# A decoder layer in one launch: expert blocks of 96 rows on TensorE column groups, row tiles pipelined into the router, the tail combined one tile ahead

## The diff under test

**Experts.** A block has 96 rows, three quarters of the array's columns. Each 96-row operand is held as three stationary operands of 32 columns, one for each of the column groups 0 to 2 (output partitions 0 to 95), which take the first three quarters of the output columns (`GW` = 384 of 512 in `gate_up`, 2 x 384 of 1024 in `down`). The last quarter is computed for the same rows, 32 rows at a time, on column group 3 (partitions 96 to 127). ACT copies gate and up out of PSUM before the transposes (three instead of two); silu and the product come after them, on transposed data. ACT copies 768 columns of the output and DVE the side columns in three pieces. Empty places hold an index out of bounds, for which gather and store move no row: POOL's queue now also stores the outputs, straight to the place (pair number) of a token's first or second expert. The store of expert n-3 follows the gather of expert n.

**Places.** The DVE chain that works out the places is shorter, POOL makes two index tables from the one read back.

**Projection to router.** The sample tile comes first and is projected in four column groups of 256 columns. Each next tile goes through norm, transposes, modulation and logits while PE projects the tiles behind it. The h2 rows get five buffers and are copied by ACT alone, while DVE routes.

**Tail.** The pairs lie in token order, so SP reads them with direct DMAs, three tiles ahead; DVE combines tile t+1 while ACT works on the root of tile t; each tile of x is written when it is done.

```diff
-CAP = P
-KB = -(-TOK // CAP)
+CAP = 96
+SIDE = CAP // 32
+GW, DW = 2 * F * SIDE // 4, D * SIDE // 4
+OB = 128
+KB = 1 - (CAP - TOK) // OB
+EMPTY = 8192.0
+ORDER = [PT] + list(range(PT))
+QD = D // 4
...
         @block.sync
+            sp.wait_ge(sem("olist"), 2)
+            for t in range(NT):
+                if t >= 3:
+                    sp.wait_ge(sem(f"pair_in{t % 3}"), 32)
+                for j in range(2):
+                    sp.dma_start(pair[t][j][0:rows[t], :], y_rows[j * TOK + t * P:j * TOK + t * P + rows[t], :]).then_inc(sem(f"pair_in{t % 3}"), 16)
+            for t in range(NT):
+                sp.wait_ge(sem("y_done"), t + 1)
...
+                sp.dma_start(dst, x[0:rows[t], t, :]).then_inc(sem("y_out"), 16)
...
         @block.gpsimd
+            def rows_load(q, index):
+                return pool.indirect_dma_start(out=hg[q][0:CAP, :], out_offset=None, in_=h2_rows,
+                                               in_offset=bass.IndirectOffsetOnAxis(ap=index, axis=0),
+                                               bounds_check=TOK - 1, oob_is_err=False)
...
+            for n in range(EXP + 1):
+                if n < EXP:
+                    if n >= 2:
+                        pool.wait_ge(sem("h_ps"), n - 1)
+                    rows_load(n % 2, toki[:, n:n + 1]).then_inc(sem(f"hg_in{n % 2}"), 16)
+                for m in ([n - 3] if n < EXP else range(EXP - 3, EXP)):
+                    if m >= 0:
+                        pool.wait_ge(sem("y_taken"), 2 * (m + 1))
+                        rows_store(m % 2, pairi[:, m:m + 1]).then_inc(sem(f"y_out{m % 2}"), 16)
...
         @block.scalar
-            for t in range(NT):
+            for i, t in enumerate(ORDER):
...
+                if t == PT:
+                    act.wait_ge(sem("x_zeroed"), 4)
+                    for g in range(4):
+                        act.activation(hg[0][0:RS, QD * g:QD * g + QD], bank(0)[HQ * g:HQ * g + HQ, 0:QD], ACT.Copy).then_inc(sem("samp"), 1)
...
+                if i >= 2:
+                    modulate_tile(i - 1)
+                act.wait_ge(sem("x1_done"), i + 1)
...
+                act.activation(yt[1][0:r, :], x[0:r, t, :], ACT.Square, accum_out=st[0:r, t:t + 1]).then_inc(sem("sq"), 1)
...
+            h2_copy(0)
             act.wait_ge(sem("router_d"), 1)
             act.activation(rtmp[1][:, 0:NT * NG], rtmp[1][:, 0:NT * NG], ACT.Exp).then_inc(sem("router_a"), 1)
+            for t in range(1, 4):
+                h2_copy(t)
             act.wait_ge(sem("router_d"), 2)
...
+                for q in range(4):
+                    act_step(4 * i + q)
+                    act_out(4 * i + q - 1, (q - 1) % 4)
+                    act_gate(4 * i + q)
...
         @block.tensor
+            def project(i):
...
+                if t == PT:
+                    for k in range(KD):
+                        for g in range(4):
+                            l = mm(bank(0)[HQ * g:HQ * g + HQ, 0:QD], hT[:, k, SEQ:TOK], wo[:, k, QD * g:QD * g + QD], k == 0, k == KD - 1)
...
+            project(0)
+            project(1)
+            transpose_in(0)
+            project(2)
+            transpose_in(1)
+            pe.wait_ge(sem("wr_in"), 32)
+            logits(0)
+            project(3)
+            transpose_in(2)
+            logits(1)
+            project(4)
+            transpose_in(3)
+            logits(2)
+            logits(3)
+            transpose_in(4)
+            logits(4)
...
             def gate_up(q):
                 for k in range(KD):
-                    l = mm(bank(2), hgT[:, k, :], wgu[q][:, k, :], k == 0, k == KD - 1)
+                    for g in range(SIDE):
+                        mm(bank(2)[HQ * g:HQ * g + HQ, 0:GW], hgT[:, k, HQ * g:HQ * g + HQ], wgu[q][:, k, 0:GW], k == 0, k == KD - 1)
+                    for g in range(SIDE):
+                        l = mm(bank(2)[CAP:P, g * P:(g + 1) * P], hgT[:, k, HQ * g:HQ * g + HQ], wgu[q][:, k, GW:2 * F], k == 0 and g == 0, k == KD - 1)
...
             def act_T():
+                for k in range(SIDE):
+                    l = tr(bank(3)[:, k * P:(k + 1) * P], gu_s[:, k * P:(k + 1) * P])
...
+            def down(q):
+                def main(k, half):
+                    for g in range(SIDE):
+                        l = mm(bank(4 + half)[HQ * g:HQ * g + HQ, 0:DW // 2], actT[:, k, HQ * g:HQ * g + HQ],
+                               wdn[q][:, k, half * (DW // 2):(half + 1) * (DW // 2)], k == 0, k == 1)
+                    return l
...
+                def side(k, g):
+                    return mm(bank(4 + g // 2)[CAP:P, g % 2 * F:g % 2 * F + F], actT[:, k, HQ * g:HQ * g + HQ],
+                              wdn[q][:, k, DW:D], k == 0 and g % 2 == 0, k == 1)
...
-                for half in range(2):
-                    for k in range(2):
-                        l = mm(bank(4 + half), actT[:, k, :], wdn[q][:, k, half * 512:half * 512 + 512], k == 0, k == 1)
+                    main(k, 0)
+                    side(k, 0)
+                    side(k, 1)
+                    main(k, 1)
+                    l = side(k, 2)
...
+                if not first:
+                    pe.wait_ge(sem("gu_taken"), n)
                 gate_up(q).then_inc(sem("gu"), 1)
...
-                pe.wait_ge(sem("act_u"), n + 1)
+                pe.wait_ge(sem("gu_taken"), n + 1)
...
         @block.vector
+                if i >= 1:
+                    modulate_tile(i - 1)
+                if i >= 2:
+                    logits_out(i - 2)
...
+            first = C2["expert"].unsqueeze(1).broadcast_to([P, NT, EXP])
+            then(tt(yplace[:, :, :], place[:, :, :], ybase.unsqueeze(1).broadcast_to([P, NT, EXP]), ALU.add))
+            then(ts(scr32[:, :, :], place[:, :, :], float(CAP), None, ALU.is_ge))
+            then(stt(place[:, :, :], place[:, :, :], float(EXP), first, ALU.mult, ALU.add))
+            then(tt(yplace[:, :, :], yplace[:, :, :], place[:, :, :], ALU.subtract))
+            then(tt(yplace[:, :, :], yplace[:, :, :], scr32[:, :, :], ALU.mult))
+            then(tt(yplace[:, :, :], yplace[:, :, :], place[:, :, :], ALU.add))
...
+            def y_sides(dst):
+                for g in range(SIDE):
+                    l = cp(dst[HQ * g:HQ * g + HQ, DW:D], bank(4 + g // 2)[CAP:P, g % 2 * F:g % 2 * F + F])
+                return l
...
+            combine(0)
             for t in range(NT):
...
+                if t + 1 < NT:
+                    combine(t + 1)
```

More of the change, by code:

```diff
@@ L107, in moe_constants @@
     tab = {}
[L108 to L114, removed]
+    tab["pair"] = np.concatenate([j * TOK + np.arange(NT)[None, :] * P + p[:, None] for j in range(2)], axis=1)
+    tab["expert"] = np.tile(np.arange(EXP), (P, 1))
+    tab["over_expert"] = (p // (KB - 1))[:, None]
+    tab["ranks"] = np.tile(1 + np.arange(OVER), (P, 1))
+    tab["empty"] = np.full((P, SLOTS // P), EMPTY)
     return side_by_side(tab)
@@ L553, in _ @@
             pool.wait_ge(sem("y_out0"), 16 * (EXP // 2))
             pool.wait_ge(sem("y_out1"), 16 * (EXP // 2))
-            for t in range(NT):
-                if t >= 2:
-                    pool.wait_ge(sem("paired"), t - 1)
-                for j in range(2):
-                    gather(pair[t % 2][j][0:rows[t], :], y_rows, placei[0:rows[t], 2 + j, t:t + 1], sem(f"pair_in{t % 2}"))
+            pool.wait_ge(sem("olist"), 1)
+            flag = pool.value_load(olisti[0:1, OVER:OVER + 1], min_val=0, max_val=OVER)
@@ L562, in _ @@
+            pool.nop().then_inc(sem("olist"), 1)
         @block.scalar
@@ L582, in modulate, with modulate_tile @@
                                        bias=modT[:, 16 * v + k, 0:1], scale=modT[:, 16 * v + 8 + k, 0:1]).then_inc(sem(f"hT_a{v}"), 1)
+            def modulate_tile(i):
+                t = ORDER[i]
+                act.wait_ge(sem("xn_used"), NT + i + 1)
+                for k in range(KD // 2):
+                    act.activation(hT[:, k, t * P:(t + 1) * P], hbank(i)[:, k * P:(k + 1) * P], ACT.Identity,
+                                   bias=modT[:, 16 + k, 0:1], scale=modT[:, 24 + k, 0:1]).then_inc(sem("hT_a1"), 1)
             def hbank(t):
@@ new lines, in transpose_in, with logits @@
+            def transpose_in(i):
+                r = rows[ORDER[i]]
+                pe.wait_ge(sem("xn"), NT + i + 1)
+                if i >= 2:
+                    pe.wait_ge(sem("lg_d"), i - 1)
+                else:
+                    pe.wait_ge(sem("gb"), 2)
+                for k in range(KD):
+                    l = tr(hbank(i)[:, k * P:k * P + r], xn2[i % 2][0:r, k * P:(k + 1) * P])
+                l.then_inc(sem("xn_used"), 1)
+            def logits(i):
+                t = ORDER[i]
+                r = rows[t]
+                pe.wait_ge(sem("hT_a1"), 4 * i)
+                pe.wait_ge(sem("hT_d1"), 4 * i + 2)
+                for k in range(KD):
+                    l = mm(hbank(i)[0:r, 0:36], hT[:, k, t * P:t * P + r], wr[:, k, :], k == 0, k == KD - 1)
```

(9 more changed lines are left out.)

413 lines of the change are left out of this document (221 added, 192 removed).

## The computation

```
g   = argmax(softmax(h2 @ w_group_router + b))             # 1 of 4 groups
top = top_k(softmax(h2 @ w_expert_router[g] + b), 2)       # 2 of 8 experts in it
y   = sum over the two of weight * (silu(h2 @ w_gate[e]) * (h2 @ w_up[e])) @ w_down[e]
x   = x + gate * rmsnorm(y) * g_post_ffn
```

## Where the time went without the edit

| | us |
|---|---|
| median of 3 runs | 1700.42 |
| lowest, highest | 1686.52, 1706.92 |
| the profiled execution | 1703.04 |
| its span, first to last instruction | 1701.2 |
| PE busy | 1433.1 (84%) |
| mean granted TensorE clock, share of full speed | 0.914 |

### One profiled run, no edit

The page is one execution under the profiler, slowest core; times in us unless marked ns, Lnnn a source line. Parts: engine busy times, 40 slices in busy tenths (PEclk is TensorE's granted clock), DMA queues, the critical chain, the costliest instruction groups (busy, mean ns, idle before and its releaser), DMA issues.

```text
span 1701.2 us, 25553 instructions
## 1 busy us (share of the span) xinstructions
PE 1433.1 (84%) x10745; PEld 805.8 (47%) x10745; DVE 523.7 (31%) x1252; ACT 309.4 (18%) x658; POOL 206.0 (12%) x231
## 2 busy tenths in 40 slices
PE   4989996649899989899999999996519999999980
PEld 1234343236566666566666666543504444444430
DVE  0030003434443444444444444313331111111115
ACT  2010001013131222322232323113100111111111
POOL 1000000021212122121212121000030000000002
PEclk8989997979897999999999999998559999999995
DMA  9861001084746757484748474630504999999933
GB/s 291 302 232 62 18 0 62 0 327 160 275 162 209 254 181 281 159 286 161 278 159 281 159 280 165 223 110 0 201 27 164 372 368 368 366 371 365 369 123 129
DMA packets 138422, 353.15 MB, mean 208 GB/s; under 512 B 13334, under 2 KB 80998, under 8 KB 120771
## 3 DMA queue, kind: packets, MB, share of 16 engines
q0 software_dynamic: 27472, 177.58, 29.0%
q1 hardware_dynamic: 106236, 157.25, 27.2%
q10 hardware_dynamic: 4608, 16.78, 2.4%
HBM read 323.47 MB, written 28.11 MB: 207 GB/s over the span
## 4 chain that ended last, share of the span: by engine, by line
PE 70%; issue 13%; DVE 8%; DMA 4%; ACT 3%; POOL 1%; SPq 1%; DVEq 0%; ACTq 0%; POOLq 0%
PE ps L782 55%; PE ps L785 15%; DMA region<-in_cache_fox_k_dram,region 2%; DMA region<-in_w_ada_dram 1%; DVE region L1572 1%; DVE ps L1568 1%; DMA region<-y_rows,region 1%; DVE region L1667 1%; DVE region L1615 1%; ACT region L660 1%; ACT region L652 1%; POOL block_rows L526 1%; DVE region L1473 0%; DVE region L1865 0%; DVE region L1858 0%
## 5 line engine op out<-in xcount | busy, mean ns | idle before, releaser
L782 PE MATMUL ps<-region 128*32 128x128 f32 (+11 forms) x8444 | 1133.7, 346 | 88.4 <-ACT region L660 16.6
L782 PEld LDWEIGHTS ps<-region 128*32 128x32 f32 (+5 forms) x8444 | 545.8, 134 | 584.3 <-issue 488.5
L785 PE MATMUL ps<-region 128*128 128x128 f32 (+3 forms) x2301 | 374.8, 293 | 131.2 <-DMA region<-h_rows,region 25.7
L785 PEld LDWEIGHTS ps<-region 128*128 128x128 f32 (+3 forms) x2301 | 268.5, 149 | 260.9 <-issue 180.4
L1539 DVE COPY region<-ps 128x512 f32<-128x512 f32 x128 | 88.5, 692 | 158.7 <-PE ps L785 158.7
L628 ACT ACTIVATE region<-ps 128x512 f32<-128x512 f32 x128 | 76.5, 597 | 320.0 <-PE ps L785 320.0
L483 POOL DMA_INDIRECT region<-in_cache_fox_v_dram,region x64 | 60.0, 937 | 341.6 <-PE ps L782 238.8
L483 POOL DMA_INDIRECT region<-in_cache_fox_k_dram,region x64 | 60.2, 941 | 215.6 <-PE ps L785 132.4
L1822 DVE TENSOR_TENSOR region<-region,ps 128x256 f32<-128x256 f32 x32 | 13.5, 421 | 223.5 <-ACT region L739 223.5
L652 ACT ACTIVATE region<-ps,region 128x128 f32<-128x128 f32 (+3 forms) x64 | 33.7, 527 | 189.9 <-DVE region L1573 103.7
L483 POOL DMA_INDIRECT region<-h_rows,region x32 | 30.0, 938 | 307.3 <-PE ps L785 306.5
(11 more groups left out here) (226 smaller groups left out, 522.6 us busy)
## 6 DMA issues: line engine op xcount, KB each, us to landing
region<-in_w_gate_dram SPq DMA_DIRECT2D x32, 1024.0 KB, 9.1
region<-in_w_up_dram SPq DMA_DIRECT2D x32, 1024.0 KB, 11.6
region<-in_w_down_dram SPq DMA_DIRECT2D x32, 1024.0 KB, 14.6
region<-in_w_ada_dram SPq DMA_DIRECT2D x12, 2048.0 KB, 8.1
y_rows<-region ACTq DMA_DIRECT2D x32, 512.0 KB, 7.4
region<-in_w_in_dram SPq DMA_DIRECT2D x3, 2048.0 KB, 8.0
region<-in_x_prompt_dram SPq DMA_DIRECT2D x2, 2048.0 KB, 12.4
y_rows<-region SPq DMA_DIRECT2D x8, 512.0 KB
```

What stands on the lines that cost most here:

```text
L782: return pe.matmul(out, l, r, start=start, stop=stop, skip_group_check=True)
L785: return pe.transpose(out, in_, ident[0:in_.shape[0], 0:in_.shape[0]])
```

## Expected

PE was taken to bound the experts (11.40 us a step, DMA next), chains of engines the stages around them. Gains 38.7 - 3.6 + 9 - 1 + 57.6 - 10 + 3 + 7 + 4.5 = 105 gave 1596 us, range 1572 to 1640.

## Timing with the edit

Run time went down by 6.2%.

The changed kernel takes 1590.68 us (median of 4 runs, 1586.52 to 1596.38) beside 1694.66 us for the kernel before (4 runs, 1686.52 to 1706.92; three of them are the three of the table further up): a ratio of 0.938, with a 95% interval of 0.931 to 0.946. The forecast was 1596. The profiled execution took 1596.38 us with a span of 1594.5, so 106.7 less span than before.

What follows compares the result with a forecast made beforehand.

Steps and rivals of the forecast that it cites:

- Part 1: Projection to router: 80.7 us for 119.4, 38.7 gained; 3.6 lost as ACT's h2 copy delays the router's first exponential.
- Part 2: Places and index: shorter DVE chain, 5.0 us for 14.10, 9 gained; POOL's three more small instructions, 1 lost.
- Part 3: Expert step: PE takes 9.6 us for 11.4, saving 1.8 in each of 32 steps, 57.6 us gained.
- DMA ... 9.5 us. That is just under PE's 9.6: Expert step: transfers need 9.8 us of 16 engines, 9.5 at share 1.03, so DMA ends the gain just below PE's step.
- Code, 10 lost: PE's expert loop grows from 17 to 75 KB; each of five jumps back waits 2 us for a fetch (0 to 24).
- Slower: code: Rival: in PE's expert loop every instruction packet is waited for, 190 us for the 10 taken, 1778; chance 0.03.
- Part 4: Tail: 3 us gained before the first combination, 7 in the tiles (27 for 33.91), 4.5 in the last write.
- the out-of-bounds rows: Rival: out-of-bounds rows still move bytes, so DMA bounds the expert step at 10.8 us, 1634; chance 0.12.
- the packing: Rival: column groups do not pack at this mix of lengths, expert step 11.6 us, 1660; chance 0.07.
- the slow fetches of code: Another wording for the rival "Slower: code": PE waits for every instruction packet in the expert loop, 1778; chance 0.03.
- the halved pipelining: Rival: pipelining yields half, some wait holding a tile back, 1616; chance 0.1.
- The loop's code stays and changes cost little: Rival: the expert loop's code stays with PE and operand-size changes cost little, step 9.5 us by DMA, 1585; chance 0.13.

Runs made afterwards that it cites:

- spread: Changed kernel with the slot table read back so that an expert's 34 rows lie all over the 96 partitions, not in the first 34; 1567.67 us, ratio 0.923.
- rows_two: Changed kernel with gathers and stores of 2 rows instead of 96 from the fifth expert on (stores: the third); 1587.55 us, one run.
- down_off: Changed kernel without the loads of w_down from the fifth expert on; 1591.57 us, one run.
- long_runs: Changed kernel with each of an expert's three weights as 8 KB in one piece per partition, in DRAM and SBUF; 1579.02 us, one run.
- half_spread: Changed kernel with the slot table read back so that an expert's 34 rows lie in 8 runs of four or five partitions; 1573.70 us, one run.
- pe_light: Changed kernel with gate_up over only 2 of the 8 blocks of features, transfers kept; 1580.38 us, one run.

## Looking back

### Why the prediction was right, and where it was not

The total was right to 5 us, but that is partly luck. Two errors of the working cancelled: the experts gained 13.7 us less than the 47.6 I gave them, and 16.4 us came from a stretch that I had not costed, most of it the clock of one execution.

- *Part 1, 38.7 gained, 3.6 lost*: 37.5 and 4.0. The projections end after 65.7 us (66.3 predicted); the last tile's way took 16.2, not 14.4: its transposes took 2.0 us at the lower clock where I had 1.1, its logits 3.6 where I had 3.0. The exponential stood 4.4 us behind the router's start (4.0 predicted).
- *Part 2, 9 gained, 1 lost*: 9.4 and 1.2; the places take 4.68 us, predicted 5.0.
- *Part 3, PE's step of 9.60 us*: 9.60 as long as nothing else interferes, and 9.6 over the whole loop in *spread*, *rows_two*, *down_off* and *long_runs*. From start to start, an undisturbed step has 5.4 us of gate_up, 1.0 of rows, 2.7 of down and 0.5 of transposes; against back-to-back passes that leaves 0.6 for the four changes of operand size, priced at 0.58.
- *"DMA ... 9.5 us. That is just under PE's 9.6"*: this step failed. The bytes were right (rows out of bounds move none: the gathers and stores moved 0.28 MB a step, not 0.79). But I divided the step's work by 16 engines, at 2.91 us for a MB of weights and at a share of 1.03, both from gathers of 128 full rows. The changed kernel had 3.10 us and 0.98 (from 1300 to 1500 us), which gives 10.7 us a step; *spread* had 2.96 and 1.06. In the changed kernel a gather's 34 rows lie in the first 34 partitions, so, as I infer from *rows_two*, *half_spread* and *spread*, in some engines only; those set the period of 10.65 us. *spread* shows what it cost: 23 us of the time.
- *Code, 10 lost*: nothing. The queue of instructions brought 6 packets in the loop's first round and none from 1291 to 1514 us, where the steps written out behind the loop begin, and *down_off* shows equal steps. My bounds (0 to 24) held it, the value taken did not. The loop has six rounds; the rival "Slower: code" reckoned with eight.
- *Part 4, 3 + 7 + 4.5 gained*: 1.3, 8.3, 5.1. From the last store to the first combination it is 9.8 us (about 9 predicted, 12.2 before), but that store is issued 2.2 us after the last product, where before it was 1.1; I had not counted that. The tiles are 25.6 and the last write 2.4.
- *Not in the sum*: the eight writes. The prediction goes through the stages from the projection on. The diff removes 4.19 MB of writes far ahead of them, which SyncE issued just before the loop's first gathers, and 7.1 us came from there; 9.3 more of the difference between the two profiled executions is the clock of one sequence, which no change caused that I could show.

Of the rivals, the out-of-bounds rows, the packing, the slow fetches of code and the halved pipelining are refuted. "The loop's code stays and changes cost little" was right on the code and wrong on the changes (0.6 us a step), and its 1585 rested on a step of 9.5 by DMA, which no run shows as the bound; *spread* reaches 1568 with PE's 9.6. The factor of 1.26 over perfect packing, worked out from the 2.38 that the Trainium skill gives for three column tiles (TensorE: Matmul & The Clock Gate, "Measured speedup vs the span model"), is not seen here with four column groups: 96 passes in 5.45 us, against 5.2 for perfect packing.

### What to carry to other kernels

When a gather or a store covers only part of its partitions, ask which DMA engines get them: here the latest pieces set the period of a stage bound by transfers, and the mean share over 16 engines (0.98) hid it. Placing full rows evenly over the partitions cost one changed access pattern and gave 23 us. And read a diff for what it takes out of the queues far ahead of the stages it is about; moving the eight writes alone gained 8 to 23 us.

### What was not expected of the hardware

- The partitions of an indirect transfer seem to be dealt to the 16 engines in runs (here of six), so that 34 rows in front load six of them: a step of 10.65 us, 10.2 with the rows in 8 runs, 9.6 with all 16. Which engine took what is not in the trace; the runs of six are inferred from these three.
- DMA's share can read 0.98 while the last pieces of a load come 5 to 7 us late; what shows it is the rate (319 against 355 GB/s) and the landing of the last piece.
- PE's granted clock fell to 0.83 over the experts in *pe_light*, where PE was busy 68% of the time, and stood at 1.00 where it was busy throughout; and single sequences of the loop ran at 0.83 or 0.98 with the same instructions, 99.6 and 88.8 us long, which is more than many a change is worth.
